# Two mixers' ends and two attentions' last steps woven into the products that follow them, on one core

## The diff under test

It has six parts. The attention's last step in each mixer runs inside the first tile of its projection (tensor_between), which waits for each chunk of heads alone; VectorE and ScalarE do the mixer's convolution remainder, root, Sigmoids and Silus in another order, the reciprocal in two halves. In swa and mla the last three steps of the attention run inside the first tile of the output projection, after chunks 1, 3 and 5 (RestOfHeads), and swa's weaving takes 28 steps in place of 26. The Silus of swa's gates go in pairs, the last pair at step 24 of 32, and the last gate tile comes ahead of the last query tile. The root that goes from the first block into the second is taken in columns, one per 128 tokens (LateColumnRoot). The bias turns beside the norm ahead of swa are dealt out as 1, 2 and 5 in place of 4 and 4, with the spread after the first. A scratch tile of some VectorE products moves from SBUF (m.T) to PSUM (m.SCALED).

```diff
@@ -165,6 +165,7 @@
         self.WORK = self.ps[:, 7, :]
+        self.SCALED = self.ps[:, 3, :]
...
@@ -338,12 +340,16 @@
                             e.wait_ge(m.splits.sem, self.rhs_ready + k0 + c + 1)
+                        if n == 0 and self.heads is not None:
+                            e.wait_ge(m.head_out.sem, self.heads.h0 + c + 1)
                         e.matmul(out, m.WH[:, s, c, 0:t.cols], H[:, k0 + c, :], start=(x == 0 and c == 0), stop=False)
                         e.matmul(out, m.WH[:, s, c, 0:t.cols], L[:, k0 + c, :], start=False, stop=False)
                         if root is not None and root.chunks:
                             root.tensor_chunk(e, k0 + c)
                         if early and LOW_LAG <= c < k - 1:
                             low(next(lows))
+                        if n == 0 and x == 0:
+                            self.tensor_between(e, c)
                     if x == len(t.units) - 1:
...
@@ -534,18 +543,20 @@
         if self.beside is not None:
-            self.beside.tensor(e, 0)
+            self.beside.tensor(e, self.beside.parts[0])
         e.wait_ge(m.inverse.sem, self.i0 + 1)
         for t in range(TT):
             ins = e.matmul(m.ps[:, 6, t * P:(t + 1) * P], m.RI[:, t:t + 1].to_broadcast([P, P]), m.IDENT[:], start=True, stop=True)
         ins.then_inc(m.spread.sem, 1)
+        if self.beside is not None:
+            self.beside.tensor(e, self.beside.parts[1])
     def scalar(self, e):
         m = self.m
         e.wait_ge(m.stat.sem, self.b + 1)
         e.activation(m.RS[:], m.ps[:, 7, 0:TT], ACT.Sqrt, bias=m.EPSC[:, 0:1], scale=1.0 / self.n).then_inc(m.root.sem, 1)
         if self.beside is not None:
-            self.beside.scalar(e, 0)
+            self.beside.scalar(e, self.beside.parts[0])
...
@@ -611,6 +622,17 @@
             t.go("sync", e)
+
+
+class RestOfHeads(Rest):
+
+
+    def __init__(self, heads, done):
+        super().__init__(heads)
+        self.steps = heads.pairs + heads.LAG + 1 - done - 3
+
+    def tensor(self, e):
+        self.threads[0].go("tensor", e, self.steps)
...
@@ -793,7 +815,8 @@
         self.root = m.next_root or ColumnRoot(m, D, m.out_gemm, m.beside_root)
-        self.R = m.ps[:, 6, :] if m.next_root is None else m.R[:]
+        self.R = m.ps[:, 6, :]
+        self.beside = m.beside_root
         m.next_root = m.beside_root = None
...
@@ -819,6 +842,8 @@
             e.activation(self.squared(c), m.X[:, c, :], ACT.Square).then_inc(m.x_squared.sem, 1)
+            if c == 1 and self.beside is not None:
+                self.beside.scalar(e, self.beside.parts[1])
...
@@ -836,12 +861,12 @@
             else:
-                e.scalar_tensor_tensor(m.T[:], self.y[:, c, :], self.gain(c), self.R, ALU.mult, ALU.mult).then_inc(*v.next())
+                e.scalar_tensor_tensor(m.SCALED, self.y[:, c, :], self.gain(c), self.R, ALU.mult, ALU.mult).then_inc(*v.next())
                 if c > 0 and self.next_gain is not None:
                     e.wait_ge(m.x_new.sem, self.x0 + c)
                     low(c - 1)
                 e.wait_ge(v.sem, v.n)
-                e.tensor_tensor(x, x, m.T[:], ALU.add).then_inc(*v.gives(m.x_new.sem, self.x0 + c + 1))
+                e.tensor_tensor(x, x, m.SCALED, ALU.add).then_inc(*v.gives(m.x_new.sem, self.x0 + c + 1))
             if self.y is None and self.next_gain is not None and c > 0:
...
@@ -901,6 +926,41 @@
         e.wait_ge(*v.last)
+
+
+class LateColumnRoot(LateRoot):
+
+
+    def __init__(self, m, renorm):
+        super().__init__(m, renorm)
+        self.i0, self.p0 = m.inverse.reserve(1), m.spread.reserve(1)
+
+    def tensor_chunk(self, e, c):
+        m = self.m
+        e.wait_ge(m.x_squared.sem, self.renorm.r0 + c + 1)
+        for t in range(TT):
+            mm = e.matmul(m.ps[:, 7, t:t + 1], self.renorm.squared(c)[:, t * P:(t + 1) * P], m.ONES[:, 0:1], start=(c == 0 and t == 0),
+                          stop=(c == DC - 1 and t == TT - 1), skip_group_check=True)
+        mm.then_inc(m.stat.sem, 1) if c == DC - 1 else mm.then_inc(m.square_used.sem, 1)
+
+    def tensor(self, e):
+        m = self.m
+        self.tensor_chunk(e, DC - 1)
+        e.wait_ge(m.inverse.sem, self.i0 + 1)
+        for t in range(TT):
+            ins = e.matmul(m.ps[:, 6, t * P:(t + 1) * P], m.RI[:, t:t + 1].to_broadcast([P, P]), m.IDENT[:], start=True, stop=True)
+        ins.then_inc(m.spread.sem, 1)
+
+    def scalar(self, e):
+        m = self.m
+        e.wait_ge(m.stat.sem, self.b + 1)
+        e.activation(m.RS[:], m.ps[:, 7, 0:TT], ACT.Sqrt, bias=m.EPSC[:, 0:1], scale=1.0 / self.n).then_inc(m.root.sem, 1)
+
+    def vector(self, e):
+        m = self.m
+        e.wait_ge(m.root.sem, self.rb + 1)
+        e.reciprocal(m.RI[:], m.RS[:]).then_inc(m.inverse.sem, 1)
+        e.wait_ge(m.spread.sem, self.p0 + 1)
...
@@ -1216,6 +1276,9 @@
         self.g0 = m.head_gated.reserve(heads // 2)
+        last = heads // 2 - 1
+        self.gates_at = {TT * c + 2: (c - 1, c) for c in range(1, last, 2)}
+        self.gates_at[TT * last - TT] = last - 1, last
...
@@ -1283,8 +1346,8 @@
             self.turned(e, s - self.LAG)
-            if s < self.pairs and s % TT == 2:
-                self.gate(e, s // TT).then_inc(m.head_gated.sem, 1)
+            for c in self.gates_at.get(s, ()):
+                self.gate(e, c).then_inc(m.head_gated.sem, 1)
             yield
...
@@ -1818,7 +1881,6 @@
                                 yield
-                    self.close(e, CC - 1)
...
@@ -1954,7 +2016,7 @@
             add(Woven(m, [Tile([(lambda i, c=c: w[:, :, GA0 + c * P:GA0 + (c + 1) * P], DC, 0)], U, vec=stay(c)) for c in range(2 * DC)],
-                      [conv_part_of(17), (att, {"tensor": n_att, "vector": n_att, "scalar": n_att})], rhs_ready=u_ready))
+                      [(att, {"tensor": n_att, "vector": n_att, "scalar": n_att}), conv_part_of(17)], rhs_ready=u_ready))
             gates_done = m.tiles
...
@@ -1968,6 +2030,9 @@
                                     ALU.subtract).then_inc(*v.gives(m.splits.sem, s_att + c + 1))
+
+                def tensor(self, e):
+                    pass
...
@@ -1977,6 +2042,8 @@
                         self.halves(e, c)
+                    conv.go("vector", e)
+                    conv.close(e, CC - 1)
                     att.go("vector", e)
...
@@ -2003,8 +2070,16 @@
                 def vector(self, e):
-                    self.root.vector(e)
+                    e.wait_ge(m.root.sem, self.root.rb + 1)
+                    for half in (slice(0, SEQ // 2), slice(SEQ // 2, SEQ)):
+                        e.wait_ge(*v.last)
+                        e.reciprocal(m.R[:, half], m.ROOT[:, half]).then_inc(*v.next())
+                        if half.start == 0:
+                            yield
+                    e.memset(m.SS[:], 0.0).then_inc(*v.next())
+                    inverse = v.last
                     yield
+                    e.wait_ge(*inverse)
                     for c in range(CC):
...
@@ -2035,15 +2110,18 @@
+                def tensor_between(self, e, c):
+                    if c == 1:
+                        att.go("tensor", e)
+
                 def scalar_tail(self, e, i, n):
-                    if n < 4:
-                        if n == 0:
-                            m.wait_tiles(e, gates_done)
-                        e.activation(G[:, 4 * n:4 * n + 4, :], G[:, 4 * n:4 * n + 4, :], ACT.Sigmoid).then_inc(m.gated.sem, 1)
+                    if n == 0:
+                        m.wait_tiles(e, gates_done)
+                    for q in {0: (0, 1), 6: (2, 3)}.get(n, ()):
+                        e.activation(G[:, 4 * q:4 * q + 4, :], G[:, 4 * q:4 * q + 4, :], ACT.Sigmoid).then_inc(m.gated.sem, 1)
                     super().scalar_tail(e, i, n)
             first = Attended(m, [Tile([(lambda i, c=c: wa[:, :, c * P:(c + 1) * P], CC, 0)], U, vec=attn_part(c)) for c in range(DC)],
-                          [(co, {"tensor": 16, "scalar": 10, "vector": 8})], rhs_ready=s_att)
-            first.needs = [(m.head_out.sem, att.h0 + HEADS // 2)]
+                          [(co, {"tensor": 16, "scalar": (1, 1, 1, 1, 3, 5, 5, 5), "vector": (0, 1, 2, 3, 4, 6, 8, 8)})], rhs_ready=s_att)
             add(first)
...
@@ -2123,24 +2201,26 @@
             st = Chunked(m, None if last else (lambda c: gcol("g_ff1", c + DC)))
-            total = LateRoot(m, st)
+            total = (LateColumnRoot if last else LateRoot)(m, st)
             def proj(c):
                 def f(g, e, i, ps):
                     e.wait_ge(m.act_out.sem, gates)
                     e.wait_ge(*v.last)
-                    e.tensor_tensor(m.T[:], ps, G[:, c, :], ALU.mult).then_inc(*g.frees())
+                    e.tensor_tensor(m.SCALED, ps, G[:, c, :], ALU.mult).then_inc(*g.frees())
                     if c > 0:
                         st.low(e, c - 1)
                     e.wait_ge(m.acc_free[g.bank(c)], g.free(0, c) + 1)
                     x = m.X[:, c, :]
```

(47 more changed lines are left out.)

## What the kernel has to compute

```
def hybrid_mixer(u, ...):                         # first block, twice
    z = u @ w_in
    y_attn = forgetting_attention(q, k, v, f_logit) @ w_attn_out        # 8 heads of 64
    y_conv = silu(rmsnorm(depthwise_conv31(glu), g_conv)) @ w_conv_out  # 512 channels
    merged = sigmoid(z[..., GA0:GC0]) * y_attn + sigmoid(z[..., GC0:]) * y_conv
    return merged @ w_out

def swa_branch(h, ...):                           # 16 heads, window 128, a sink and a bias each
    o = sliding_window_attention(q, k, v, sinks, rel_bias)
    return (o * silu(z)) @ w_out

def mla_branch(h, ...):                           # 16 heads, causal
    o = causal_block_attention(q, k, v)
    return (o * silu(z)) @ w_out

h = h + rmsnorm_2(branch(rmsnorm_2(h, pre)), post)   # second block, each of its four layers
```

## The kernel as it stood

| | before |
|---|---|
| device time, median of 3 runs | 3454.16 us (3453.6 to 3456.85) |
| profiled execution: its time, its span | 3455.12 us, 3453.3 us |
| TensorE busy | 3316.1 us (96%), 16266 matmuls |
| VectorE, ScalarE, GpSimd busy | 1845.3 us, 1130.3 us, 1384.7 us |
| mean granted TensorE clock | 0.982 of full speed |
| share of TensorE in the chain that ended last | 81% |

### Profiler output for the unedited kernel

The page is one execution under the profiler, slowest core; times in us unless marked ns, Lnnn a source line. Parts: engine busy times, 40 slices in busy tenths (PEclk is TensorE's granted clock), DMA queues, the critical chain, the costliest instruction groups (busy, mean ns, idle before and its releaser), DMA issues.

```text
span 3453.3 us, 43947 instructions
## 1 busy us (share of the span) xinstructions
PE 3316.1 (96%) x16266; PEld 2620.1 (76%) x16266; DVE 1845.3 (53%) x2926; ACT 1130.3 (33%) x1846; POOL 1384.7 (40%) x691
## 2 busy tenths in 40 slices
PE   9999999899999999999999999998999979998998
PEld 7888877678888688887767888876786666776676
DVE  5533378676433464334877643336445638574753
ACT  3222234422222322223443222223325643343332
POOL 4444464344444344445544444442242223322332
PEclk9999999899999999999999999999999989999999
DMA  5333332144433344333313443344641212322221
GB/s 145 92 114 95 100 92 62 47 128 131 131 91 110 101 124 139 89 101 92 80 41 95 127 132 90 96 154 140 199 122 55 62 49 62 64 45 61 87 86 49
DMA packets 632956, 335.02 MB, mean 97 GB/s; under 512 B 97773, under 2 KB 622702, under 8 KB 631246
## 3 DMA queue, kind: packets, MB, share of 16 engines
q1 hardware_dynamic: 608062, 286.80, 29.8%
q10 hardware_dynamic: 23680, 44.32, 3.5%
q0 software_dynamic: 1040, 1.57, 0.1%
HBM read 308.65 MB, written 23.98 MB: 96 GB/s over the span
## 4 chain that ended last, share of the span: by engine, by line
PE 81%; DVE 10%; issue 4%; ACT 3%; POOL 2%; DVEq 0%; ACTq 0%; POOLq 0%
PE ps L341 24%; PE ps L332 24%; PE ps L342 24%; PE ps L1112 2%; PE ps L1078 1%; PE ps L1102 1%; POOL WL L268 1%; DVE UH L431 1%; PE ps L511 1%; DVE TURN L440 1%; DVE UL L434 1%; DVE T L839 1%; DVE UL L830 0%; DVE SS L443 0%; POOL YP L1849 0%
## 5 line engine op out<-in xcount | busy, mean ns | idle before, releaser
L268 POOL TENSOR_TENSOR WL<-RAW,WH 128x1024 fp32r<-128x1024 f32 (+4 forms) x606 | 1296.0, 2140 | 2036.1 <-ACT WH L290 2035.9
L341 PE MATMUL ps<-UH,WH 128*128 128x512 f32 x3056 | 1222.4, 400 | 52.3 <-DVE UL L830 21.5
L342 PE MATMUL ps<-UL,WH 128*128 128x512 f32 x3056 | 1198.8, 392 | 0.0
L290 ACT ACTIVATE WH<-RAW 128x1024 fp32r<-128x1024 f32 (+4 forms) x605 | 571.1, 945 | 1176.9 <-PE ps L332 1122.3
L332 PE MATMUL ps<-UH,WL 128*128 128x512 f32 x3056 | 804.6, 395 | 0.7 <-POOL WL L268 0.7
L341 PEld LDWEIGHTS ps<-UH,WH 128*128 128x128 f32 x3056 | 576.8, 189 | 208.9 <-issue 41.5
L332 PEld LDWEIGHTS ps<-UH,WL 128*128 128x128 f32 x3056 | 572.0, 188 | 133.7 <-issue 12.4
L342 PEld LDWEIGHTS ps<-UL,WH 128*128 128x128 f32 x3056 | 577.4, 189 | 122.7 <-issue 4.7
L341 PE MATMUL ps<-HH,WH 128*128 128x512 f32 x704 | 273.9, 389 | 0.0
L342 PE MATMUL ps<-HL,WH 128*128 128x512 f32 x704 | 273.9, 389 | 0.0
L379 DVE TENSOR_TENSOR PRE<-ps,R 128x512 f32<-128x512 f32 x144 | 99.4, 691 | 291.6 <-PE ps L332 287.6
(11 more groups left out here) (433 smaller groups left out, 3475.1 us busy)
## 6 DMA issues: line engine op xcount, KB each, us to landing
RAW<-w_ff_in SPq DMA_DIRECT2D x176, 512.0 KB, 3.8
RAW<-w_in SPq DMA_DIRECT2D x72, 512.0 KB, 3.9
RAW<-w_ff_out SPq DMA_DIRECT2D x64, 384.0 KB, 3.4
RAW<-w_ff_out SPq DMA_DIRECT2D x64, 320.0 KB, 3.1
RAW<-d_w_in SPq DMA_DIRECT2D x24, 512.0 KB, 3.8
CM<-cm_dram ACTq DMA_DIRECT2D x8, 1088.0 KB, 9.8
RAW<-b_w_in SPq DMA_DIRECT2D x17, 512.0 KB, 3.7
RAW<-w_out SPq DMA_DIRECT2D x16, 512.0 KB, 3.7
```

The costliest lines, as they stand in the source:

```text
L268: e.tensor_tensor(m.WL[:, s, 0:k, :], m.RAW[:, r, 0:k, :], m.WH[:, s, 0:k, :].bitcast(F32), ALU.subtract).then_inc(m.low_ready.sem, 1)
L290: e.activation(m.WH[:, s, 0:k, :], m.RAW[:, r, 0:k, :], ACT.Copy).then_inc(m.high_ready.sem, 1)
L341: e.matmul(out, m.WH[:, s, c, 0:t.cols], H[:, k0 + c, :], start=(x == 0 and c == 0), stop=False)
L342: e.matmul(out, m.WH[:, s, c, 0:t.cols], L[:, k0 + c, :], start=False, stop=False)
```

## Forecast, written ahead of the run

The prediction took TensorE to bound the kernel, busy 3316.1 of 3453.3 us. Terms of 15, 10, 5, 3 and 2 us sum to 35 us, of which 32 us were kept: 3422 us, range 3406 to 3440.

## Timing with the edit

Faster: a run takes 1.5% less time than it did.

The changed kernel takes 3403.75 us (median of 4 runs, 3402.12 to 3405.23) against 3453.97 us before: 50.2 us less, a ratio of 0.9852 with a 95% interval of 0.984 to 0.9864.

A forecast was written before the change was run, and what follows sets the result against it.

The forecast's parts named there:

- 3 us of clock: At the mixers' ends, under a granted clock of 0.72 and 0.80: 3 us won from the clock, besides idle time.
- The mixers: forecast 15 us: At the ends of both mixers: 12 us of idle time plus 3 us of clock, 15 us won.
- the 12 us forecast: At the mixers' ends: 12 of TensorE's 16.4 us of idle time won.
- one long reciprocal: At the mixers' ends: TensorE's 3.80 us bank wait lies behind VectorE's long reciprocal; two halves with an eviction between should fit.
- swa: forecast 10 us: At swa's end, 13.0 of 40 us idle: early Silu pairs remove late table swaps, three steps go under projection's first tile; 10 us.
- mla's end: forecast 5 us: At mla's end, 7.1 of 50 us idle: the same overlap with the projection's first tile gives 5 us.
- The norms: forecast 3 and 2 us: Between the blocks, a four-column reciprocal wins 3 us; ahead of swa, fewer bias turns before the spread win 2 us.
- Scratch in PSUM, counted as nothing: The move of scratch to PSUM was counted as worth nothing.
- The 3 us kept back: Taken off the 35 us sum, leaving 32 us: in-order queues, two Sigmoids in a row and joined steps delay weight splits.

## Afterwards

### Why the time fell below the forecast range

The kernel got faster because TensorE, which bounds it, stood idle for 36.9 us less (137.2 to 100.3) and was busy for 15.0 us less (3316.1 to 3301.1), with more matmuls. The prediction had the direction and the places right, and sized the idle time nearly right. The step that failed is the clock: it added "3 us of clock" at the mixers' ends, and none at the ends of swa and mla. There TensorE's busy time fell by 17.1 us: 11.9 us in the mixers, 3.6 us at mla's end and 1.6 us in swa. That is 14.1 us more than forecast, most of the 18 us between the 3422 us predicted and the 3403.75 us measured. Other places took part of it back, above all the norm between the blocks, whose 56 added matmuls and slower clock cost 2.7 us of busy time.

**The clock, as a price of its own.** In the kernel before, the granted clock averaged 0.92 to 0.93 over the mixers and over swa and 0.88 at mla's end. Over the matmuls right behind a wait it was 0.50, 1.2 GHz: from 661.2 to 665.0 us in the first mixer, behind a wait of 3.80 us, and from 3159.67 to 3165.0 us at mla's end, behind one of 2.28 us. So such a wait was paid for again in the tile behind it. A run of the kernel before showed this without the change: 55 extra matmuls, whose results nobody reads, in TensorE's waits at the ends of swa and mla made the kernel faster, 3446.88 us against 3456.69 us, and each of the two stretches 4.1 us shorter; the clock of mla's end rose from 0.88 to 1.00. The Trainium skill, in "TensorE: Matmul & The Clock Gate" (section "HAM oscillation — how this bites in real kernels"), tells of a kernel whose short bursts of matmuls, between waits for transfers, each start at half clock. This trace agrees, though its waits are for other engines: matmuls stand 0.43 us apart behind mla's last wait and 0.24 us apart where that wait is filled.

**The mixers: forecast 15 us, measured 24.7 us.** Idle time fell by 12.8 us, near the 12 us forecast; the clock gave 11.9 us in place of 3, where up to 1.6 us in a mixer vary between profiles of the same code. With all of the mixers' parts undone and the rest of the change kept, they lasted 21.9 us longer again. The largest part is the root: with the dealing of root, Sigmoids and Silus put back alone, the wait of 3.8 us for a bank came back in both mixers and the mixers lasted 12.4 us longer. The order of the two threads is worth little here (1.8 and 0.3 us put back alone, and 0.9 us in each gate product ahead of these stretches). What is left of the 21.9 us, some 7.4 us if the parts simply add up, goes to the values step inside the projection's first tile and to the convolution's end, which moved with it; neither was run alone.

**The mechanism of the mixers' wait was misread.** The prediction named one long reciprocal, and its two halves as the cure. With the reciprocal whole again, after the first tile, and all else as changed, the mixers lasted 128.23 and 128.24 us against 128.13 and 128.04 us. The trace of the kernel before held the answer: ScalarE did a Sigmoid of 1.91 us and a table load before the square root, and VectorE waited 3.84 us for the root before it divided.
```profile
652.59 1.91 ACT L2042 ACTIVATE G<-G 128x2048 f32<-128x2048 f32 x1
...
654.51 1.28 ACT L486 ACT_TABLE_LOAD   x1
...
655.81 0.69 ACT L486 ACTIVATE TURN<-ps,EPSC 128x512 f32<-128x512 f32 x1
...
656.53 3.35 DVE L492 RECIPROCAL R<-TURN 128x512 f32<-128x512 f32 x1 [3.84 <-ACT TURN L486]
```
These are lines of the timeline before, first mixer. That ScalarE's order is the cause rests on this trace and on two runs: the wait came back with that order, the whole reciprocal and the old dealing of VectorE's scaling steps, and stayed away with the whole reciprocal alone. The dealing of those steps was not run apart.

The change puts the root ahead of the third tile's weight split and the later Sigmoids out of the way, and that also shrank the next limit: when the wait in the kernel before was filled with 16 matmuls, the clock stayed up behind it, but TensorE then stood 2.47 us for a weight split that ScalarE did late, and the time stayed (ratio 1.0004, 0.9993 to 1.0016). There the clock alone was not enough. In the changed kernel 1.19 us of such a wait for weights are left, behind the two later Sigmoids.

**swa: forecast 10 us, measured 12.5 us; mla's end: forecast 5 us, measured 8.5 us.** The terms were right in idle time (10.9 and 4.9 us) and lacked the busy part. mla's end has only the joined steps, so the 8.5 us are theirs, 3.6 us of them by the clock; in swa the paired Silus, the two steps more in the weaving and the joined steps were not run apart. The trace shows the 4.14 us wait for a table swap gone, and 0.84 us left of the wait for the last heads.

**The norms: forecast 3 and 2 us, measured 1.8 and 1.7 us.** Both steps hold, the first for less than its 3 us. Between the blocks the wait fell from 7.03 to 2.54 us and idle time by 4.4 us in all, but busy time rose by 2.7 us: there are 56 matmuls more, and the spread and the matmuls behind it ran at a granted clock of 0.50 (the spread took 2.07 us, and 1.05 us ahead of swa).

**Scratch in PSUM, counted as nothing.** The side input of the first layer became 1.9 us shorter (49.99 to 48.13 us). The line that adds a product to X took up to 2.85 us with its scratch in SBUF, at most 0.69 us with it in PSUM. Lines of the tile views before and after (nanoseconds: minimum, median, maximum):
```profile
L2137 DVE TENSOR_TENSOR X<-X,T x16: 677/708/2850, 1161.3 to 2343.7; 128x512 f32<-128x512 f32 x16
```
```profile
L2215 DVE TENSOR_TENSOR X<-X,ps x16: 672/686/690, 1147.0 to 2313.9; 128x512 f32<-128x512 f32 x16
```
Behind the addition of 2.85 us TensorE waited 3.24 us for the squares of its result; the wait at the same place is 1.07 us after. That this caused the 1.9 us is argued from the trace and was not run. The square root's table is also loaded earlier there, but in the kernel before that load starts at 1187.09 us, and the 1.9 us show at the matmul of 1184.53 us already.

**The 3 us kept back** for queues that run in order did not show as a loss of their own: whatever the joined steps cost lies within the stretches of swa and mla, which gained more than was forecast.

### What to carry to other kernels

Price a wait of TensorE twice where TensorE is the limit behind it: its length, and the half clock of the matmuls that follow, read as the granted clock of the stretch. Before counting on the second part, look which engine would be late next if the tiles ran at full clock; such a fill won 8.2 us at two projections and nothing at two others. When a long operation seems to hold a bank, look at what its engine waited for before it began: here the order of another engine's list mattered, and the length of the operation did not.

### What the runs showed of the hardware

Adding work made the kernel faster: 55 matmuls in waits, 25 of them at mla's end, raised the granted clock there from 0.88 to 1.00 and cut the time by 0.28% (ratio 0.9972, 0.9962 to 0.9982).

An addition on VectorE with both inputs in SBUF stretched from 0.68 to 2.85 us while GpSimd made a weight's low part (lines of the timeline before):
```profile
1179.71 2.37 POOL L268 TENSOR_TENSOR WL<-RAW,WH 128x1024 fp32r<-128x1024 f32 x1 [2.27 <-ACT WH L290]
1179.79 2.85 DVE L2137 TENSOR_TENSOR X<-X,T 128x512 f32<-128x512 f32 x1
```
After, with one input in PSUM, the same addition took 0.68 us beside a GpSimd operation of 2.39 us:
```profile
1165.68 2.39 POOL L270 TENSOR_TENSOR WL<-RAW,WH 128x1024 fp32r<-128x1024 f32 x1 [2.69 <-ACT WH L292]
1165.75 0.68 DVE L2215 TENSOR_TENSOR X<-X,ps 128x512 f32<-128x512 f32 x1
```
The Trainium skill, in "SBUF — State Buffer" (section "SBUF: two separate sides"), states that VectorE operations with two SBUF inputs and GpSimd operations that read SBUF share a pair of ports, which one of them holds for its whole instruction. This trace agrees: 2.85 us is about the rest of GpSimd's 2.37 us and the addition's own 0.68 us.
